# Where ScalarE and VectorE take their attention steps in a stream of gathered rows: two units behind TensorE in place of three and six

### What is the reference?

```python
def attend(qn, qr, q_pos, kn, kr, ckv, k_pos, w_uv):
    s = (jnp.einsum('bqhd,bkhd->bhqk', qn, kn) + jnp.einsum('bqhd,bkd->bhqk', qr, kr))
    s = jnp.where(k_pos[None, :] <= q_pos[:, None], s * ATTN_SCALE, NEG_INF)
    p = jax.nn.softmax(s, axis=-1)
    o_lat = jnp.einsum('bhqk,bkc->bqhc', p, ckv)
    return jnp.einsum('bqhc,chd->bqhd', o_lat, w_uv)
...
# experts, 8 heads x 16 picks a token; eidx from top-16 of product keys
    a = jax.nn.gelu(jnp.einsum('thkd,td->thk', expert_u[eidx], h), approximate=False)
    return jnp.einsum('thk,thkd->td', g * a, expert_v[eidx])
```

### Which lines change?

The lags of the attention steps of the first three spans become a constant of their own, 2 on ScalarE (was 3) and 2 on VectorE (was 6). Beside the first span's attention no units run yet, so `due` is bounded by zero there. The steps after attention, and those of decoding, keep their lags.

```diff
-        LAG_ACT, LAG_DVE, LAG_POOL = 3, 6, 8
+        LAG_ACT, LAG_DVE, LAG_POOL, LAG_ATT = 3, 6, 8, 2
...
                 if c == 0:
                     channel_gate(c, 0)
                 for x in range(n + 4):
-                    units(due(c, x - PRE[c], LAG_ACT))
+                    units(due(c, x - PRE[c], LAG_ATT))
                     if c and x == 0:
                         act.wait_ge(ranked, c)
                     if 3 <= x < n + 3:
...
                 if c == 0:
                     dve.wait_ge(conv_in, 32)
                 for x in range(len(items[c]) + 3):
-                    units(due(c, x - PRE[c], LAG_DVE))
+                    units(due(c, x - PRE[c], LAG_ATT))
                     if x < len(items[c]):
                         att_maxima(c, x)
                     if x >= 3:
```

### Where does the old version spend its time?

The page is one execution under the profiler, slowest core; times in us unless marked ns, Lnnn a source line. Parts: engine busy times, 40 slices in busy tenths (PEclk is TensorE's granted clock), DMA queues, the critical chain, the costliest instruction groups (busy, mean ns, idle before and its releaser), DMA issues.

```text
span 3568.2 us, 33708 instructions
## 1 busy us (share of the span) xinstructions
PE 3056.8 (86%) x9760; PEld 1701.5 (48%) x9760; DVE 2519.1 (71%) x5659; ACT 1353.6 (38%) x3972; POOL 1099.6 (31%) x1252
## 2 busy tenths in 40 slices
PE   7988998788899999577878898899688989779877
PEld 4536884344555554243444454455345545456421
DVE  3223138987677789977677767789987787766864
ACT  2222114378312333465662222343344544423343
POOL 0000004333233233333343233334343334333342
PEclk9998899788999999788899999999898999867999
DMA  3203349999999999999999999999999999989998
GB/s 124 70 35 123 111 131 421 406 392 399 379 422 423 395 363 357 362 400 410 398 420 422 422 417 422 409 421 403 411 404 414 386 416 417 397 352 422 421 421 368
DMA packets 235103, 1274.63 MB, mean 357 GB/s; under 512 B 45198, under 2 KB 65486, under 8 KB 99366
## 3 DMA queue, kind: packets, MB, share of 16 engines
q0 software_dynamic: 152064, 1107.36, 76.0%
q1 hardware_dynamic: 81126, 160.72, 12.7%
q10 hardware_dynamic: 1728, 4.39, 0.3%
HBM read 1258.98 MB, written 13.40 MB: 357 GB/s over the span
## 4 chain that ended last, share of the span: by engine, by line
PE 41%; DMA 21%; DVE 19%; ACT 6%; issue 4%; POOL 1%; DVEq 0%; POOLq 0%; ACTq 0%
DMA tl_uv<-in_uv,tl_idx 21%; PE tl_f L972 15%; PE tl_f L1234 7%; DVE tl_uv L1570 7%; PE tl_f L1262 5%; DVE tl_acc L1551 4%; PE tl_f L1178 3%; PE tl_f L1245 2%; PE tl_f L1033 2%; PE tl_f L1146 1%; PE tl_f L1097 1%; PE tl_f L1169 1%; ACT L1309 1%; ACT L1422 1%; ACT tl_w L1293 1%
## 5 line engine op out<-in xcount | busy, mean ns | idle before, releaser
L903 POOL DMA_INDIRECT tl_uv<-in_uv,tl_idx x1056 | 1048.0, 992 | 1818.2 <-PE tl_f L972 1104.6
L972 PE MATMUL tl_f<-tl_uv,tl_diag 128*128 128x512 f32 (+1 forms) x2568 | 1321.6, 657 | 272.5 <-ACT tl_diag L1281 271.7
L1570 DVE CUSTOM_DVE_ANT_0 tl_uv<-tl_uv,tl_f 128x1024 f32<-128x1024 f32 x1056 | 1266.3, 1215 | 403.5 <-DMA tl_uv<-in_uv,tl_idx 389.3
L972 PEld LDWEIGHTS tl_f<-tl_uv,tl_diag 128*128 128x128 f32 (+1 forms) x2568 | 496.1, 204 | 940.3 <-issue 492.7
L1309 ACT ACTIVATE tl_ge<-tl_a 128x1 f32<-128x1 f32 x1056 | 209.7, 199 | 1145.8 <-DVE tl_a L1570 1143.5
L1551 DVE SCALAR_TENSOR_TENSOR tl_acc<-tl_uv,tl_w,tl_acc 128x1024 f32<-128x1024 f32 x406 | 520.0, 1281 | 78.9 <-ACT tl_w L1293 78.7
L1293 ACT ACTIVATE tl_w<-tl_ge,tl_weight 128x1 f32<-128x1 f32 x1024 | 301.5, 294 | 33.3
L1281 ACT ACTIVATE tl_diag<-K,tl_w 128x128 f32<-128x128 f32 (+1 forms) x642 | 255.2, 398 | 79.5 <-PE tl_f L972 60.7
L1262 PE MATMUL tl_f<-H,w_tail 128*128 128x384 f32 (+2 forms) x1024 | 263.2, 412 | 8.3 <-DVE H L1895 8.2
L1234 PE MATMUL tl_f<-H,w_tail 128*128 128x256 f32 (+2 forms) x768 | 234.9, 462 | 1.0 <-DVE tl_ya L1841 1.0
L1262 PEld LDWEIGHTS tl_f<-H,w_tail 128*128 128x128 f32 x1024 | 179.4, 194 | 104.6 <-issue 38.2
(11 more groups left out here) (244 smaller groups left out, 2908.8 us busy)
## 6 DMA issues: line engine op xcount, KB each, us to landing
w_tail<-in_w_merge SPq DMA_DIRECT2D x80, 512.0 KB, 7.7
w_tail<-in_w_peer SPq DMA_DIRECT2D x64, 576.0 KB, 7.8
w_tail<-in_w_conv SPq DMA_DIRECT2D x36, 512.0 KB, 7.8
tl_uv<-in_uv,tl_idx POOLq DMA_INDIRECT x1056, 15.4
w_tail<-in_w_mix SPq DMA_DIRECT2D x32, 512.0 KB, 7.8
X<-in_cache SPq DMA_DIRECT2D x48, 128.0 KB, 11.1
X<-in_x SPq DMA_DIRECT2D x8, 536.0 KB, 6.7
o_y<-tl_acc ACTq DMA_DIRECT2D x8, 512.0 KB, 7.9
```

The costliest lines, as they stand in the source:

```text
L903: pool.indirect_dma_start(UV[:, u % RING, :], None, d["uv"], bass.IndirectOffsetOnAxis(ap=which, axis=0)).then_inc(landed[u % RING], 16)
L972: mm = pe.matmul(Y[0:m, half * 512:(half + 1) * 512], DG[:, (pe_count[u] - 1) % DIAGS, 0:m], UV[:, u % RING, D + half * 512:D + (half + 1) ...
L1570: dve.tensor_tensor_reduce(UV[:, u % RING, 0:D], UV[:, u % RING, 0:D], HP[:], 1.0, 0.0, ALU.mult, ALU.add, A[:, t % 2, i:i + 1]).then_inc( ...
```

### What were the times without the change?

| | |
|---|---|
| median of 3 runs | 3571.18 us (3571.14 to 3574.99) |
| profiled execution | 3570.0 us, span 3568.2 us |
| TensorE, matmul | 3056.8 us (86%) |
| VectorE | 2519.1 us (71%) |
| ScalarE | 1353.6 us (38%) |
| GpSimd | 1099.6 us (31%) |
| moved by DMA | 1274.63 MB, mean 357 GB/s |
| mean granted clock of TensorE | 0.906 |
| chain that ended last | PE 41%, DMA 21%, DVE 19%, ACT 6%, issue 4% |

### What was expected?

The prediction took gathered-row transfers to bound the kernel beside attention: 3571 us, less 3 for TensorE's shorter waits, plus 5 for VectorE's stall, less 2 for the reciprocals, given as 3571 us, range 3548 to 3593.

### Did it help?

Change in run time: +0.7%.

The changed kernel took 3600.0 us (3599.44 to 3600.97, 4 runs), the kernel before 3573.09 us beside it: ratio 1.007, 95% interval 1.0053 to 1.0087. That is slower by 27 us, and outside the stated range.

The account below looks back on a forecast made before the run.

Parts of the forecast that it names:

- ScalarE one unit earlier brings only gains: Attention of second and third spans: TensorE gets banks and the exponential sooner, likely 3 us; ScalarE skips reciprocal waits, 2 us.
- the way to a slower kernel: Second span: VectorE's stall is 3.5 us a step, costing 41 us, about 3607 us; slower given 0.27 overall.
- VectorE's step against the pace: Second span: VectorE's 6.2 us step becomes 8.2 us with the stall, 0.2 us over the transfers' 8.0 us.
- the gathered rows set the pace beside attention: Second and third spans: row transfers bound each step, DMA share 1.02, and the queues never run dry.
- TensorE's waits for the exponential and for banks would shrink: Waits of 38.9 + 18.9 us (second span) and 39.5 us (third) shorten; at most 25 us gained, likely 3.
- VectorE's new wait: VectorE waits for ScalarE's copies about 2 us a step, costing 5 us over the second span's 24 steps.
- ScalarE would be spared the reciprocals' wait: ScalarE no longer waits 16.1 us for VectorE's reciprocals; some 2 us come back.
- the third span has room: Beside the third span's attention VectorE is busy 11.1 of 15.4 us a step, so the stall fits.

### Why was the prediction wrong?

The kernel became 27 us slower, and in the trace the second span's attention alone grew by 24.9 us, from 229.2 to 254.1 us. The main cause is ScalarE's attention step at a lag of two units there. ScalarE (ACT in the views) now comes to its copies of transposes, values and scores before TensorE (PE) has made them. It stands for TensorE there, and the unit whose diagonal TensorE needs before its next attention step comes behind that stand, behind the exponential and behind two table loads. TensorE's wait for diagonals rose from 8.4 to 47.1 us between 709 and 900 us. In every kernel run with the copies at two it is 38 to 47 us, and in every one with the copies at three, 8 to 13 us. With ScalarE at two and VectorE left at six as before the change, the kernel was the slowest of all, 3619.12 us. From there, with the exponential left at two but put ahead of the copies, and the copies at three, it took 3563.71 us. So the exponential one unit earlier does no harm where it stands ahead of the copies. Whether the longer lag of the copies would do without the exponential's new place is open, as the two were changed together.

Some 30 of these 55 us came back in another way as well: with all of ScalarE's step still at two, and VectorE's reciprocals, for which ScalarE's values wait, taken early, the kernel took 3589.07 us. The 25 us from there to 3563.71 us came only with ScalarE's split step.

Why a lag of three was enough and two is not can be read from the order of the code: a step of that span holds 2.9 units (240 units times 12 of 996 ticks), so a lag of three puts the next step's units ahead of the copies and a lag of two puts the last of them behind. This is argued and not swept. The third span fits it: a step there holds 6.3 units (400 times 18 of 1140 ticks), more than either lag, and TensorE waited 79.3 us for diagonals from 1500 to 1870 us before the change already, and 115.9 us after it.

The second cause: VectorE takes the maxima no later in its order than ScalarE takes the copies, and stands still for them, 149.9 us over both spans. With ScalarE back at three and VectorE also at three it still stood 121.3 us, and the kernel took 3582.73 us against 3571.74 us, so VectorE's lag of three costs about 11 us even where ScalarE has its old one.

The parts do not add up to the 27 us in one way only. With ScalarE at two, VectorE's lag at six, four and two gave 3619, 3588 and 3600 us, so on the way by four ScalarE's lag costs about 16 us and the last two units of VectorE's lag about 11 us more. On the way by six, ScalarE's lag costs 47 us and VectorE's gives some 20 back. ScalarE at three with VectorE at two was not run.

Point by point:

- That ScalarE one unit earlier brings only gains, 3 us from shorter waits of TensorE and 2 us from the reciprocals: this is the step that failed, a cost that the sum left out. ScalarE's lag of two, with VectorE's old lag, cost 47 us by itself, and in its best company 16 us. The prediction did name ScalarE's waiting for fresh scores and the table load before the next unit, but only as the way to a slower kernel, where it lengthened VectorE's stall and gave 3607 us. That they hold up the diagonal for TensorE was in no term. It weighed VectorE's step against the pace and not ScalarE's, though ScalarE was as busy, 31.30 of 40 us, in the same stretch before the change.
- That the gathered rows set the pace beside attention and the queues would not run dry: right beside the third span (share 1.02 before and after), wrong beside the second (1.02 to 0.92, 390 to 354 GB/s in the stretch from 820 to 860 us). The small price of both halves rested on this premise. A share of 1.02 says that the transfers set the pace now; it doesn't say how much delay in emptying the ring of ten slots it bears.
- That TensorE's waits for the exponential and for banks would shrink: right. The first fell from 38.9 to 20.4 us in the second span, the second from 39.5 to 3.1 us in the third. It paid nothing: in the second span the waits for the exponential and for banks fell by 25.8 us together and that for diagonals grew by 38.7 us, and in the third it took the same time over, banks and diagonals together being 118.8 us before and 119.0 us after.
- That VectorE's new wait would be about 2 us a step and cost 5 us: the mechanism was right and the size off. From 709 to 900 us it was 55.8 us over 20 waits, 2.8 us each and up to 6.4 us, and with both engines at a lag of three the loss was 11 us.
- That ScalarE would be spared the reciprocals' wait for 2 us: the wait fell from 16.1 us to nothing in that span. Its worth depends on the lag: with ScalarE at two and VectorE's maxima at six, early reciprocals were worth 30 us.
- That the third span has room, with 15.4 us a step: right. With the change beside the second span alone the kernel took 3598.81 us, the whole loss within the noise. The third span's attention took 445.7 us before, 451.3 us in the changed kernel and 443.1 us in this one, so a few us beside it are not ruled out.

The table loads in this loop took 1.28 us each, two in a step, one before the exponential and one before the next gelu. The Trainium skill, "ScalarE: Activation LUTs", section "What ACT_TABLE_LOAD costs", gives about 1283 ns for the load, and this case's trace agrees with its 1.28 us.

### What carries over to other kernels?

When several in-order engines follow one stream with a fixed lag, compare each lag with the number of units in a step of the loop (here this is read from the order of the code and was not swept), and ask for every engine what it does behind the step that the leader needs before the leader's next step. Parts of a step that wait for nothing fresh (here the exponential) can move forward alone, while those that read what the leader has just made want the longer lag: so split, the kernel took 3563.71 us, 0.26% less than the kernel before beside it (interval 0.11 to 0.4%). When one engine's lag is shortened, look whether the results that another gives it (here the reciprocals, worth 30 us) have to come forward too.

### What did the runs show that was not expected?

- Half of a slower change, done alone, was slower than the whole: 3619.12 us for ScalarE's lag of two against 3600.0 us for both. With ScalarE at two, the best of the three lags tried for VectorE was four, in the middle; with ScalarE at three, VectorE at six beat three, 3571.74 to 3582.73 us.
- An engine's total of waiting was a poor price: with both engines at three, VectorE's 121.3 us on ScalarE's copies came with 11 us of loss, and with ScalarE at two and VectorE at four, its 34.7 us with 16 us. Nor do TensorE's wait for diagonals and ScalarE's for TensorE, taken as totals, put the kernels with ScalarE at two in the order of their times.
- With ScalarE's lag shortened by a single unit and VectorE's left at six, the DMA share from 820 to 860 us went from 1.02 to 0.87, though ten slots are in the ring.
